# Where a weight ring takes up two extra slots, and how TensorE fills two waits

### What does this kernel compute?

```python
logits = (x @ w_router) + b_router
top_v, top_i = lax.top_k(logits, 2)
gates = one_hot(top_i) weighted by softmax(top_v)
for e in range(8):                       # gate, up: 1024 x 1376; down: 1376 x 1024
    out += gates[:, e] * ((silu(x @ wg[e]) * (x @ wu[e])) @ wd[e])
```

### What was edited?

Three things. (1) The two extra slots join at step 8 of the unrolled part, not at 17, and the order of the slots behind them is another. Steps 8 to 10 are gate steps of a pair. (2) The fill matmuls use 64 of the 128 columns of ones and write the upper half of another bank; there are 11 and 6 of them. (3) The wait for the expert order ahead of the second fill is taken out.

```diff
-FILL_MASK, FILL_TOK = 10, 17
+FILL_MASK, FILL_TOK = 11, 6
...
-JOIN = 17
-TAIL_ORDER = (11, 12, 6, 7, 8, 9, 10, 0, 1, 2, 3, 4, 5)
+TAIL_ORDER = (11, 12, 10, 8, 9, 0, 1, 2, 3, 4, 5, 6, 7)
...
 def slot_of(n, final=False):
     t = n - LEAD
     if t < 0:
         return t + FIRST
-    return TAIL_ORDER[(t - JOIN) % len(TAIL_ORDER)] if final and t >= JOIN else t % (2 * PER) % NSLOT
+    return TAIL_ORDER[(t - 8) % len(TAIL_ORDER)] if final and t >= 8 else t % (2 * PER) % NSLOT
...
 def used_before(n, final=False):
     t = n - LEAD
-    if not final or t < JOIN:
+    if not final or t < 8:
         return n + 1 - (FIRST if t % (2 * PER) < FIRST else NSLOT)
...
             def fill(n):
                 for _ in range(n):
-                    pe.matmul(bank(0, P), ones, ones, start=True, stop=True)
+                    pe.matmul(ps[64:128, 1, 0:P], ones[:, 0:64], ones, start=True, stop=True)
             fill(FILL_MASK)
             pe.wait_ge(mask_ready, 1)
...
             mm.then_inc(pos_mm, 1)
-            pe.wait_ge(ids_ready, 1)
             fill(FILL_TOK)
             pe.wait_ge(tokl_ready, 3)
             pe.wait_ge(tokz_ready, 1)
```

### What did one profiled run look like?

One profiled execution on the slowest core, in us unless ns is written; L12 is line 12 of the kernel. 1 busy time (PEld: TensorE's weight loads), 2 busy tenths in 40 slices (PEclk: granted clock), 3 DMA queues, 4 the chain that ended last, 5 costly groups with the idle time before them and its releaser, 6 DMA issues.

```text
span 878.5 us, 13832 instructions
## 1 busy us (share of the span) xinstructions
PE 828.1 (94%) x5136; PEld 647.0 (74%) x5136; DVE 562.9 (64%) x980; ACT 389.5 (44%) x574; POOL 247.8 (28%) x206
## 2 busy tenths in 40 slices
PE   9699899999989999999999998999999998999984
PEld 8368778999989999848778987887876442865322
DVE  7959767666865566567952599899855231963104
ACT  6185444455324432378241296686733021750002
POOL 7863114222334462435111001504214000140003
PEclk9989999999999999999999899999999999999998
DMA  9600723754565531560310299898989999999991
GB/s 295 191 1 4 262 94 108 245 171 124 156 176 154 170 114 50 153 190 4 125 76 1 83 422 346 323 312 282 380 322 394 423 419 421 423 413 421 421 411 61
DMA packets 87890, 200.75 MB, mean 229 GB/s; under 512 B 25984, under 2 KB 47728, under 8 KB 87824
## 3 DMA queue, kind: packets, MB, share of 16 engines
q1 hardware_dynamic: 87024, 198.86, 62.1%
q10 hardware_dynamic: 576, 0.59, 0.2%
q0 software_dynamic: 224, 0.43, 0.2%
HBM read 198.25 MB, written 1.61 MB: 227 GB/s over the span
## 4 chain that ended last, share of the span: by engine, by line
PE 63%; DVE 19%; DMA 8%; issue 4%; ACT 3%; SPq 2%; POOL 1%; DVEq 0%; ACTq 0%; POOLq 0%
PE ps L1266 6%; PE ps L1265 6%; PE ps L1267 6%; PE ps L1449 5%; PE ps L1568 4%; DMA wraw_d<-in_moe_w_gate 4%; DVE D L1743 4%; PE ps L1552 3%; PE ps L1553 3%; PE ps L1555 3%; PE ps L1311 3%; DMA wraw_d<-in_moe_w_up 2%; DVE M L1743 2%; PE ps L1681 2%; PE ps L1682 2%
## 5 line engine op out<-in xcount | busy, mean ns | idle before, releaser
L1265 PE MATMUL ps<-Md,split_u 128*128 128x288 f32 (+2 forms) x304 | 89.7, 295 | 0.0
L1267 PE MATMUL ps<-Md,split_u 128*128 128x288 f32 (+2 forms) x304 | 89.1, 293 | 0.0
L1743 DVE TENSOR_TENSOR xb<-xb,ps 128x288 f32<-128x288 f32 x80 | 33.2, 450 | 64.6 <-PE ps L1449 29.1
L813 POOL TENSOR_TENSOR wrnd_g<-wraw_g,wrnd_g 128x1024 fp32r<-128x1024 f32 (+1 forms) x6 | 17.4, 2892 | 180.5 <-ACT wrnd_g L983 180.5
L1743 DVE TENSOR_TENSOR wrnd_g<-wraw_g,wrnd_g 128x1376 fp32r<-128x1376 f32 (+2 forms) x31 | 48.6, 1587 | 14.4 <-ACT wrnd_g L983 14.2
L1266 PE MATMUL ps<-hbr,split_u 128*128 128x288 f32 (+1 forms) x192 | 57.1, 297 | 0.0
L1267 PEld LDWEIGHTS ps<-Md,split_u 128*128 128x128 f32 (+2 forms) x304 | 56.9, 187 | 0.0
L1265 PEld LDWEIGHTS ps<-Md,split_u 128*128 128x128 f32 (+2 forms) x304 | 56.8, 187 | 0.1
L1743 DVE TENSOR_TENSOR wrnd_u<-wraw_u,wrnd_u 128x1376 fp32r<-128x1376 f32 (+2 forms) x34 | 56.3, 1687 | 0.0
L977 ACT ACTIVATE split_u<-raw 128x1024 fp32r<-128x1024 f32 (+2 forms) x38 | 39.6, 1048 | 36.4 <-PE ps L1267 36.4
L1743 DVE TENSOR_TENSOR wrnd_d<-wraw_d,wrnd_d 128x1376 fp32r<-128x1376 f32 (+2 forms) x20 | 34.1, 1732 | 33.8 <-ACT wrnd_d L983 33.8
(11 more groups left out here) (449 smaller groups left out, 2255.9 us busy)
## 6 DMA issues: line engine op xcount, KB each, us to landing
wraw_g<-in_moe_w_gate SPq DMA_DIRECT2D x31, 688.0 KB, 10.3
wraw_u<-in_moe_w_up SPq DMA_DIRECT2D x29, 688.0 KB, 16.8
wraw_u<-in_moe_w_down SPq DMA_DIRECT2D x32, 512.0 KB, 12.6
wraw_d<-in_moe_w_gate SPq DMA_DIRECT2D x22, 688.0 KB, 8.2
wraw_g<-in_moe_w_down SPq DMA_DIRECT2D x28, 512.0 KB, 15.2
raw<-in_ffn_w_gate SPq DMA_DIRECT2D x20, 512.0 KB, 4.6
raw<-in_ffn_w_up SPq DMA_DIRECT2D x20, 512.0 KB, 4.4
raw<-in_ffn_w_down SPq DMA_DIRECT2D x20, 512.0 KB, 4.0
```

What stands on the lines that cost most here:

```text
L1265: pe.matmul(out, w_hi, x_hi, start=start, stop=False)
L1267: return pe.matmul(out, w_lo, x_hi, start=False, stop=stop)
L1743: return dve.tensor_tensor(o, a, b, op)
```

### How fast was the old version?

| | before |
|---|---|
| median of 3 runs | 878.18 us |
| profiled execution, its time / span | 880.37 / 878.5 us |
| granted TensorE clock, mean | 0.982 |
| TensorE (PE) busy | 828.1 us, 94% |
| VectorE (DVE) busy | 562.9 us, 64% |
| ScalarE (ACT) busy | 389.5 us, 44% |
| DMA, 440 to 520 us: GB/s by stretch | 46, 0, 0, 2, 403 |
| DMA, 520 to 680 us, four stretches of 40 us | 341, 321, 348, 351 GB/s |
| DMA, 680 to 840 us, four stretches of 40 us | 421, 422, 417, 420 GB/s |

### What was expected?

The prediction took the DMA to bound the kernel from about 657 us to the last weight. It summed 878.2 + 12 (hole, net) - 1.5 (fills) to about 888.5 us, range 883.5 to 893 us, slower 0.88.

### What happened to the run time?

The kernel now needs 1.3% more time.

After, the kernel takes 889.42 us (median of 4 runs, 888.57 to 890.15) against 877.98 us before on the same occasions: a ratio of 1.0127, 95% interval 1.0108 to 1.0146. It is 11.4 us slower by the medians (by the ratio 9.5 to 12.8 us); the forecast was 888.5 us. All runs of it on record lie between 886.36 and 891.75 us.

What follows compares the result with a forecast made beforehand.

Steps and rivals of the forecast that it cites:

- The tail is bound by the weight queue: From about 657 us to the last weight the DMA binds, near 420 GB/s without a gap; earlier empty-queue time is paid at the end.
- The empty stretch: From about 632 to 650 us, behind step 8's wait for the last gather: 6.7 MB still to move, 16 us at 423 GB/s.
- What is won back: Before's thin slices from 650 to 655 us and slightly thin ones to 670 us give back 3 to 4.5 us together.
- The net: Empty stretch from about 632 to 650 us less what is won back to 670 us: about 12 us more.
- The way to the other side: TensorE sets the tail, burst after 650 us fills the hole: about 876.5 us; chances given: within 0.5% 0.08, faster 0.04.
- The fills: Both fills, ahead of the mask's products and the gather: 1.5 us won, though a slower gather clock may take some back.
- The first fill: Ends at about 495.2 us; a cheaper one would free the mask's products up to 1 us sooner.
- The second fill: Holds TensorE until the gather starts at 503.40 us, though its first needed low half is done near 502.4: at most 1 us.

### Why was the prediction right on the hole, and what it had wrong of the fills?

The main cause of the measured 11.4 us: the load of step 8 was put into a slot that becomes free only with the last token gather, and SyncE, which issues in order, stood 21.0 us at it with every later weight load behind it. The queue ran dry, from 632 to 650 us it moved 15 GB/s in place of 374, and the tail, which both kernels spend at 420 GB/s from 680 to 840 us, could not make that up. With the ring's change alone the kernel took 889.03 us against 877.62; with the same ring and the two late slots moved from steps 8 and 9 to steps 15 and 16 it took 877.42 us, the time of before.

- **The tail is bound by the weight queue.** Right: from 680 to 840 us both kernels move 420 GB/s, and the bytes that are missing at 680 us, turned into time, are the loss to within a microsecond or two.
- **The empty stretch, forecast as 16 us.** Measured 15.4 us: 6.46 MB at 420 GB/s against the trace of before, 14.6 us against that of the kernel with only the fills changed, which has the old ring too.
- **What is won back, forecast as 3 to 4.5 us.** Measured 4.2 us: before had 245 GB/s from 650 to 657.5 us and 394 to 680 us, after 418 and 414. The forecast was read from the same trace of before, so this says little of other runs: before with only the fills changed had 370 and 380 GB/s there, and 2.7 us are won back. The net is 11.2 us by the one trace and 11.9 us by the other, beside 11.4 us between the medians; it was put at about 12.
- **The way to the other side: TensorE sets the tail, and the burst makes up for the hole, 876.5 us.** It did not happen. TensorE did wait 5.6 us for the hidden product after the hole, but the weights were late at that time anyway, and the queue was full from 650 to 840 us. That the loss goes with the missing bytes is borne out by entering the two slots at step 11: the queue was dry for about 8 us in place of 17, 1.4 to 2.1 us of weights were missing at 680 us, and the kernel took 878.81 us, 1.2 us more than before (ratio 1.0022, 1.0003 to 1.0042).
- **The fills, forecast to win 1.5 us.** This is the step that failed, and that the time was forecast to 0.9 us all the same is in part luck: 1.5 us is small beside the range of 883.5 to 893 us. With the fills changed alone the kernel took 876.90 us against 877.62, ratio 0.9995 (0.9979 to 1.0011). The interval alone leaves room for 1.5 us, but the traces show at most 0.4 us of it. From the expert order on VectorE to the start of the last four up loads ahead of the gate chunks it is 124.66 us in before and 124.49 with the ring alone changed, both with wide fills. With narrow ones it is 124.27 us where the gather had the full clock (fills alone changed) and 124.70 where it had half (the kernel after). The two terms fall one by one:
  - The first fill was taken to be cheaper. Eleven narrow fills last a little longer than ten wide ones: 2.62 against 2.48 us at the full clock, 4.28 against 4.11 us in the two executions where the clock fell. At the full clock neither holds the mask's products, which then wait 0.22 and 0.43 us for VectorE. From the start of the last sums of squares ahead of the fill to the expert order on VectorE it was 6.10 us with narrow and 6.11 us with wide fills in the runs at the full clock.
  - The second fill did stop holding the gather, which in the kernel after waited 2.05 us for VectorE and not the other way round. But VectorE's own chain is the later one: from the expert order to the first low half of the gathered tokens it takes 8.03 us before and 8.03 us after, and in neither does the timeline of VectorE show a wait between the two. TensorE held up nothing that VectorE needed. That could have been read from VectorE's rows in the trace of before, had they been followed one step further than the gather's operands.

VectorE's rows with the expert order and that first low half, in the kernel before and then after (start, us):

```profile
497.73 0.17 DVE L2183 CAST ids_sb<-G 128x8 int32<-128x8 f32 x1
505.76 0.41 DVE L1743 TENSOR_TENSOR hbr<-ps,hbr 128x256 fp32r<-128x256 f32 x1
```

```profile
496.64 0.17 DVE L2181 CAST ids_sb<-G 128x8 int32<-128x8 f32 x1
504.67 0.41 DVE L1741 TENSOR_TENSOR hbr<-ps,hbr 128x256 fp32r<-128x256 f32 x1
```

505.76 - 497.73 and 504.67 - 496.64 are both 8.03 us. The kernel after is 1.1 us ahead in these rows, but no gain of the fills is seen in that: its first fill starts at 489.90 us and that of before at 491.17, so it is ahead already where nothing was changed.

The first fill at the full clock, wide (the ring alone changed) and narrow (the fills alone changed), each with the product behind it, and the gather's first row in the kernel after:

```profile
490.79 2.48 PE L1515 MATMUL ps<-ones_r 128*128 128x128 f32 x20
493.70 0.93 PE L1520 MATMUL ps<-G,ones_r 32*128 32x8 f32 x6 [0.43 <-DVE G L1742]
490.71 2.62 PE L1516 MATMUL ps<-ones_r 128*64 128x128 f32 x22
493.55 0.93 PE L1521 MATMUL ps<-G,ones_r 32*128 32x8 f32 x6 [0.22 <-DVE G L1742]
501.31 0.58 PE L1538 MATMUL ps<-Me 128*128 128x256 f32 x1 [2.05 <-DVE Me L2170]
```

The Trainium skill, page "DMA: Bandwidth & Descriptors", section "Anatomy of one DMA — SWDGE (gpsimd) path", says that the DMA engines themselves never wait on a semaphore; the wait is held by the sequencer that issues. The trace agrees for loads issued by SyncE: a single wait of 21.0 us, no issue between 626.29 and 647.88 us, and rates down to 0 GB/s, although slots 8 to 10 were free for the loads behind: with the two late slots moved to steps 15 and 16, six loads into slots 8 to 10 went out from 625.95 us on. The Trainium skill, page "TensorE: Matmul & The Clock Gate", section "Back-to-back issue gap", says that in a stream of weight loads and matmuls the spacing is set by both. The rows of the fills agree so far that the moving columns alone do not set it: at the full clock a fill's instruction, with 128 moving columns, takes 0.119 us (2.62 / 22) with 64 stationary columns and 0.124 us (2.48 / 20) with 128, and the gather's, with 256 moving columns, stand 0.12 us apart in the kernel before. Why half the stationary columns save only 4% stays open.

### What carries over to other kernels?

Where one engine issues all loads in order, a slot is judged by when it becomes free at the moment its load comes up in the order, not by the depth that it adds: put a slot that frees late where the loads before it keep the queue full until then. Price an empty queue in bytes: what it does not move, less what the kernel would have left unmoved anyway up to the stage that runs at full rate, divided by that rate. Here that was good to a microsecond or two, and it needs traces of executions whose times are near the median. And before an engine's shorter wait is counted as won, follow the engine that it waits for to the next operation on the path; if that one already runs without a wait, nothing is won.

### What did the runs show of the hardware that was not expected?

The clock under the same code was not the same from run to run. The ten wide fills took 4.11 us in the profiled run of before, where the granted clock was 0.57 over 491.2 to 495.2 us, and 2.48 us with the clock at 1.00 in the run with the ring changed alone, with the same instructions ahead of them; the eleven narrow ones did the same, 4.28 us at 0.57 and 2.62 us at 1.00. What decided the level in a run stays open. After the shorter second fill the kernel after began its gather at half clock, 1.2 GHz (0.50 from 500 to 506 us), and the kernel of before with only the fills changed had 1.00 from 500 us on in its profiled run, with the same short fill. With the two slots moved to steps 15 and 16 the gather had 0.55 in the same stretch, and the kernel took the time of before all the same: half the clock in the gather cost nothing that these times show.
